# Output projection by Strassen's seven products instead of eight, with its weight sums made in place on VectorE

**Profiler page.** How to read it: one execution, slowest core, us unless ns; L and a number is a source line. 1 busy time by engine, 2 the same in 40 slices (tenths; PEclk the granted TensorE clock), 3 DMA queues, 4 the chain that set the end, 5 groups by cost and what they waited for, 6 DMA issues and landing times.

```text
span 206.9 us, 2749 instructions; the slowest of 8 cores (205.0 to 206.9 us)
## 1 busy us (share of the span) xinstructions
PE 198.7 (96%) x1010; PEld 166.8 (81%) x1010; DVE 144.7 (70%) x250; ACT 116.2 (56%) x218; POOL 46.5 (22%) x44
## 2 busy tenths in 40 slices
PE   7899999999999999999999999999999999999970
PEld 6599888988888878888888888788888788888860
DVE  0678398999988998697599979849624835452423
ACT  4368374738999459935995774395305561411120
POOL 1003000005900900402039926666000000000000
PEclk9999999999999999999999999999999999999996
DMA  5999798296050860000852205891058202323203
GB/s 107 272 286 295 232 306 286 55 276 207 2 105 6 218 182 0 0 3 13 209 183 51 55 2 104 204 235 68 0 78 226 101 3 101 101 101 105 101 0 101
DMA packets 14428, 25.78 MB, mean 125 GB/s; under 512 B 1408, under 2 KB 4544, under 8 KB 14416
## 3 DMA queue, kind: packets, MB, share of 16 engines
q1 hardware_dynamic: 13840, 24.55, 42.9%
q0 software_dynamic: 288, 0.60, 1.7%
q10 hardware_dynamic: 288, 0.46, 0.7%
HBM read 22.99 MB, written 2.62 MB: 124 GB/s over the span
## 4 chain that ended last, share of the span: by engine, by line
PE 93%; DMA 3%; DVE 1%; SPq 0%; issue 0%; ACT 0%; DVEq 0%
PE wide L447 21%; PE proj_a L447 21%; PE proj_b L447 21%; PE wide L511 6%; PE wide L575 4%; PE pv L613 4%; PE pv L514 3%; DMA wq_raw<-in_w_in 3%; PE proj_a L511 2%; PE wide L514 2%; PE wide L491 2%; PE wide L441 2%; PE pv L447 1%; PE pv L441 1%; PE pv L495 1%; PE wide L495 1%
## 5 line engine op out<-in xcount | busy, mean ns | idle before, releaser
L447 PE MATMUL wide<-ring,yt 128*128 128x512 f32 (+1 forms) x216 | 44.7, 367 | 0.0
L447 PEld LDWEIGHTS wide<-ring,yt 128*128 128x128 f32 x216 | 37.2, 189 | 6.8 <-DVE ring L1035 0.3
L447 PE MATMUL proj_b<-ring,xt 128*128 128x512 f32 x144 | 35.6, 394 | 0.0
L1035 DVE TENSOR_TENSOR ring<-ring_raw,ring 128x1024 fp32r<-128x1024 f32 x24 | 29.8, 1260 | 8.1 <-ACT ring L698 7.9
L447 PE MATMUL proj_a<-ring,xt 128*128 128x512 f32 x144 | 35.2, 393 | 0.0
L447 PEld LDWEIGHTS proj_a<-ring,xt 128*128 128x128 f32 x144 | 26.6, 188 | 5.4
L447 PEld LDWEIGHTS proj_b<-ring,xt 128*128 128x128 f32 x144 | 26.5, 188 | 5.3
L698 ACT ACTIVATE ring<-ring_raw 128x1024 fp32r<-128x1024 f32 x24 | 24.4, 1051 | 7.9 <-DMA ring_raw<-in_w_out 7.8
L372 POOL TENSOR_SCALAR_AFFINE_SELECT probs_t<-probs_t 128x512 fp32r<-128x512 f32 x16 | 14.6, 931 | 38.5 <-ACT probs_t L698 35.1
L839 ACT ACTIVATE squares_out<-wide 128x512 f32<-128x512 f32 (+1 forms) x9 | 4.9, 548 | 27.1 <-PE wide L447 27.1
L511 PE MATMUL wide<-xt,wq 128*128 128x512 f32 x54 | 15.3, 392 | 0.0
(11 more groups left out here) (155 smaller groups left out, 338.9 us busy)
## 6 DMA issues: line engine op xcount, KB each, us to landing
ring_raw<-in_w_in SPq DMA_DIRECT2D x16, 512.0 KB, 7.2
ring_raw<-in_w_out SPq DMA_DIRECT2D x8, 512.0 KB, 6.4
wq_raw<-in_w_in SPq DMA_DIRECT2D x6, 384.0 KB, 11.7
xt_raw<-in_x_turned SPq DMA_DIRECT2D x7, 320.0 KB, 9.0
xs<-in_x_rows SPq DMA_DIRECT2D x4, 512.0 KB, 5.4
out<-xs SPq DMA_DIRECT2D x7, 256.0 KB, 2.7
wq_raw<-in_w_in SPq DMA_DIRECT2D x6, 128.0 KB, 6.3
ws_raw<-in_w_spatial SPq DMA_DIRECT2D x1, 512.0 KB, 15.2
```

Of the source, the lines that this page charges most:

```text
L447: ins = pe.matmul(target, stationary(part), moving(w), start=(first and part == 0 and w == 0), stop=(last and part == 1))
L1035: dve.tensor_tensor(ring_part(ring, g, i, 1), ring_part(ring_raw, g, i, 1), ring_part(ring, g, i, 0).bitcast(F32), ALU.subtract).then_inc( ...
```

**Old kernel.**

- time, median of 3 runs (lowest to highest): 208.18 us (207.59 to 208.59)
- profiled execution, span of the slowest core: 206.9 us (205.0 to 206.9 over the 8 cores)
- PE busy (weight loads beside it): 198.7 us, 96% (166.8 us, 81%)
- VectorE (DVE) busy: 144.7 us, 70%
- ScalarE (ACT) busy: 116.2 us, 56%
- GpSimd (POOL) busy: 46.5 us, 22%
- DMA: 25.78 MB, 125 GB/s
- chain that ended last: PE 93%, DMA 3%, DVE 1%

**Computes.**

```python
h = rms_norm(x, pre_g)
a_uv, a_z, q, k, v, b_z = jnp.split(h @ w_in, splits, axis=-1)
u, vv = jnp.split(jax.nn.gelu(a_uv), 2, axis=-1)
y_a = chunked_spatial_gating(u, vv, ln_g, ln_b, w_s, b_s) * jax.nn.silu(a_z)
y_b = sliding_window_sink_attention(q, k, v, sinks, rel_bias) * jax.nn.silu(b_z)
y = jnp.concatenate([y_a, y_b], axis=-1) @ w_out          # float32
return x + rms_norm(y, post_g)
```

**Patch.** The four blocks form two pairs (p = 0: blocks 0 and 1, p = 1: blocks 2 and 3). For each pair, the blocks' rows, the two halves of y's columns (branch B: `q_t`, branch A: the turned `u_act`) and the two halves of `w_out`'s rows and columns make 2 x 2 problems, which seven products (j = 1 to 7) solve. A product is 4 row tiles x 3 matmuls of 512 columns. Each weight factor serves p = 0 and p = 1. Four weight factors are sums of quarters of `w_out` (`sum_w`), three are quarters as they are; all seven are split. Four y factors of a pair are sums (`sum_factor`), three are not. Products are added up partly in PSUM, partly on VectorE (`sum_steps`, `sum_sums`, `sum_y`). Quarters are loaded by 1 MB each; two of them are loaded a second time, since their places are overwritten by sums. The first product is copied to SBUF by ScalarE (`copy_first`). `square_y` reads a piece of `y_gained` instead of its bank where the piece was summed there. Blocks are finished in the order 1, 3, 0, 2.

```diff
+        PRODUCTS = [(1, 0), (1, 1), (7, 0), (7, 1), (6, 0), (6, 1), (5, 0), (5, 1), (2, 0), (4, 0), (4, 1), (3, 0),
+                    (3, 1), (2, 1)]
+        W_QUARTERS = {(r, c): wo_rows[:, KH * (2 - r):KH * (3 - r), HALF * (c - 1):HALF * c]
+                      for r in (1, 2) for c in (1, 2)}
...
+        W_SUM_ORDER = (5, 7, 6, 4)
...
+        PIECES = [(1, HALF, D, (5, 0)), (3, HALF, D, (5, 1)), (0, 0, HALF, (2, 0)), (1, 0, HALF, (4, 0)),
+                  (3, 0, HALF, (4, 1)), (0, HALF, D, (3, 0)), (2, HALF, D, (3, 1)), (2, 0, HALF // 2, (2, 1)),
+                  (2, HALF // 2, HALF, (2, 1))]
+        FINISHED = PART_ORDER = (1, 3, 0, 2)
+        OUT_CHUNKS = [(t, a, e) for t in FINISHED for u, a, e, _ in PIECES if u == t]
         BESIDE = len(OUT_CHUNKS) - 2
+        DIRECT = (2, 8)
+        SUMMED = [o for o in range(len(PIECES)) if o not in DIRECT]
+        LAST_PIECE = {t: max(o for o, piece in enumerate(PIECES) if piece[0] == t) for t in FINISHED}
...
+            def load_w(place, quarter):
+                sp.dma_start(wo_raw[:, place], W_QUARTERS[quarter]).then_inc(wo_in[place], 16)
+            sp.wait_ge(w_used, PAIRS * ZB + 1)
+            load_w(6, (1, 1))
+            sp.wait_ge(w_used, PAIRS * ZB + 2)
+            load_w(7, (1, 2))
+            sp.wait_ge(w_used, PAIRS * ZB + 3)
+            load_w(4, (2, 2))
+            sp.wait_ge(attended, OWN)
+            for t in range(2):
+                sp.dma_start(xs[:, t, :], x_rows[t + 1]).then_inc(xs_in[t], 16)
+            sp.wait_ge(w_used, PAIRS * ZA + 3)
+            load_w(2, (2, 1))
+            sp.wait_ge(multiplied, nth(1, 1) + 1)
+            load_w(6, (2, 1))
+            sp.wait_ge(multiplied, nth(7, 1) + 1)
+            load_w(7, (2, 2))
+            sp.wait_ge(multiplied, nth(6, 1) + 1)
+            for t in range(2, OWN):
+                sp.dma_start(residual(t), x_rows[t + 1]).then_inc((late_in, xs_in[1])[t - 2], 16)
...
+            def multiply(j, p, target, columns, first):
+                for k in range(KH):
+                    if p == 0 and k % 2 == 0:
+                        wait_w_lo(pe, j, k // 2)
+                    for part, w in ((0, 0), (0, 1), (1, 0)):
+                        ins = pe.matmul(target, factor(j, p, part)[:, k, :], (w_hi, w_lo)[w][j][:, k, columns],
+                                        start=first and k == part == w == 0, stop=k == KH - 1 and part == 1,
+                                        skip_group_check=not first)
+                    if (j, p, k) == (1, 1, 1):
+                        turn_y(2)
+                        turn_y(3)
+                ins.then_inc(multiplied, 1)
+            def project_y():
+                whole = slice(0, HALF)
+                for j, p in PRODUCTS:
+                    wait_factor(pe, j, p)
+                    if j == 1:
+                        multiply(j, p, first_banks[p], whole, True)
+                    elif j == 7:
+                        if p == 1:
+                            pe.wait_ge(proj_read, OWN * ZA)
+                        multiply(j, p, step_banks[p], whole, True)
+                    elif j == 6:
+                        if p == 1:
+                            pe.wait_ge(proj_read, OWN * ZA)
+                        multiply(j, p, sum_banks[p], whole, True)
+                    elif j == 5:
+                        pe.wait_ge(sums_summed, p + 1)
+                        multiply(j, p, sum_banks[p], whole, False)
+                    elif j == 4:
+                        pe.wait_ge(steps_summed, p + 1)
+                        multiply(j, p, step_banks[p], whole, False)
+                    elif j == 3:
+                        pe.wait_ge(y_summed, p + 1)
+                        multiply(j, p, sum_banks[p], whole, False)
+                    else:
+                        pe.wait_ge(first_copied, p + 1)
+                        if p == 0:
+                            multiply(j, p, first_banks[p], whole, False)
+                        else:
+                            early, last = slice(0, HALF // 2), slice(HALF // 2, HALF)
+                            pe.wait_ge(y_summed, SUMMED.index(3) + 1)
+                            multiply(j, p, early_bank[:, early], early, True)
+                            multiply(j, p, first_banks[p][:, last], last, False)
...
-            at(116, turn_y, 0)
-            at(123, turn_y, 1)
+            at(118, turn_y, 0)
+            at(118, turn_y, 1)
...
+            def split_w(j):
+                if j == 1:
+                    wait_w_in(act, 6, 3)
+                    act.wait_ge(mixed, 4)
+                elif j == 7:
+                    act.wait_ge(b_gated, OWN)
+                elif j == 6:
+                    act.wait_ge(w_used, PAIRS * ZA + 1)
+                elif j == 5:
+                    act.wait_ge(w_used, PAIRS * ZA + 2)
+                elif j == 4:
+                    wait_w_lo(act, 6, 1)
+                elif j == 2:
+                    wait_w_in(act, 6, 4)
+                    act.wait_ge(multiplied, nth(1, 1) + 1)
                 else:
...
+                    wait_w_in(act, 7, 4)
+                    act.wait_ge(multiplied, nth(7, 1) + 1)
+                for c in range(2):
+                    tiles = slice(2 * c, 2 * c + 2)
+                    if j in W_SUM_ORDER:
+                        wait_w_summed(act, j, 1 if j == 4 else c)
+                    copy(w_hi[j][:, tiles, :], w_raw[j][:, tiles, :]).then_inc(wo_hi_set, 1)
+            def factor_hi(j, p):
+                if j == 1:
+                    act.wait_ge(b_gated, 2 * p + 1)
+                elif j in (2, 4):
+                    act.wait_ge(y_turned, 2 * p + (1 if j == 2 else 2))
+                else:
+                    wait_summed(act, j, p)
+                wait_place(act, j, p)
+                copy(factor(j, p, 0), unsplit(j, p)).then_inc(factor_hi_set, 1)
...
+            split_w(1)
             gate_silu()
             copy_attention(3)
-            split(WO, 0)
             leave(ZA, 0)
-            split(WO, 1)
-            split(WO, 2)
-            turned_hi(0, 1)
+            factor_hi(1, 0)
+            factor_hi(1, 1)
             leave(ZA, 1)
-            split(WO, 3)
-            turned_hi(0, 0)
-            turned_hi(1, 1)
+            split_w(7)
+            factor_hi(7, 0)
+            factor_hi(7, 1)
             leave(ZA, 2)
-            split(WO + 1, 0)
-            turned_hi(1, 0)
-            split(WO + 1, 1)
+            factor_hi(2, 0)
+            factor_hi(4, 0)
+            split_w(6)
+            factor_hi(5, 0)
+            factor_hi(6, 0)
+            factor_hi(3, 0)
+            split_w(5)
             leave(ZA, 3)
-            split(WO + 1, 2)
-            split(WO + 1, 3)
-            for o, (t, a, e) in enumerate(OUT_CHUNKS):
+            copy_first(0)
+            factor_hi(4, 1)
+            factor_hi(2, 1)
+            factor_hi(5, 1)
+            factor_hi(6, 1)
+            copy_first(1)
+            factor_hi(3, 1)
+            split_w(2)
+            split_w(4)
+            split_w(3)
+            for o in range(len(PIECES)):
                 square_y(o)
-                if e == D and t + 2 < OWN:
-                    turned_hi(t + 2, 1)
-                    turned_hi(t + 2, 0)
...
+            def sum_w(j, half):
+                if half == 0:
+                    if j == 5:
+                        wait_w_in(dve, 6, 3)
+                        wait_w_in(dve, 7, 3)
+                        dve.wait_ge(w_used, PAIRS * (ZB + 1))
+                    elif j == 7:
+                        wait_w_in(dve, 4, 3)
+                        wait_w_summed(dve, 5, 1)
+                    elif j == 6:
+                        wait_w_summed(dve, 7, 1)
+                    else:
+                        wait_w_in(dve, 2, 3)
+                        wait_w_summed(dve, 6, 1)
+                tiles = slice(2 * half, 2 * half + 2)
+                left, right = {5: (6, 7), 7: (4, 7), 6: (5, 4), 4: (4, 2)}[j]
+                dve.tensor_tensor(w_raw[j][:, tiles, :], wo_raw[:, left, tiles, :], wo_raw[:, right, tiles, :],
+                                  ALU.add).then_inc(wo_summed, 1)
+            def split_w(j):
+                for c in range(2):
+                    tiles = slice(2 * c, 2 * c + 2)
+                    wait_w_hi(dve, j, c)
+                    if j == 1 and c == 0:
+                        wait_w_summed(dve, 5, 1)
+                    if j == 5 and c == 0:
+                        wait_w_summed(dve, 6, 1)
+                    if j == 6 and c == 0:
+                        dve.wait_ge(w_used, PAIRS * (ZA + 1))
+                    dve.tensor_tensor(w_lo[j][:, tiles, :], w_raw[j][:, tiles, :], w_hi[j][:, tiles, :].bitcast(F32),
+                                      ALU.subtract).then_inc(wo_lo_set, 1)
+            def sum_factor(j, p):
+                a, b = 2 * p, 2 * p + 1
+                wait_place(dve, j, p)
+                target = factor_raw(j, p)
```

(190 more changed lines are left out.)

180 lines of the change are left out of this document (116 added, 64 removed).

**Estimate beforehand.** TensorE set the pace before; VectorE's added work was to make it wait and lengthen the end. Tenth product at 185.4 us plus a 23 us end gives 208, plus 5 backlog 213; predicted 214 us, range 207 to 220.

**After the run.** New time over old: 1.0222, so slower.

The changed kernel takes 212.9 us, the kernel before 208.2 us. The ratio is 1.0222, 95% interval 1.0187 to 1.0257: slower by 2.2%, or 4.6 us by the ratio. In four of the six executions of the changed kernel, the profiled one among them, two of the eight cores ran at a granted clock of about 0.847 and took about 227 us; the times and ratios in this document leave such executions out, so that 212.9 us rests on two.

What follows compares the result with a forecast made beforehand.

Steps and rivals of the forecast that it cites:

- TensorE is spared 24 matmuls: Output projection: 168 matmuls of 512 columns instead of the equal of 192, sparing TensorE 24 x 0.208 = 5.0 us.
- The 0.208 us: Output projection: forecast time of one matmul, from 48 matmuls filling each 10.00 us at full granted clock.
- VectorE gets 34.5 us more: VectorE: half sums and weight splits cost 17.6 us, 24.5 operations of 128x512 cost 16.9 us; busy 82 of 87 us.
- TensorE's backlog: TensorE waits for weight splits, freed banks and the gated activations behind them; put at 5 us.
- the waits for weight splits: TensorE was to wait for VectorE's weight splits, as one part of the 5 us backlog.
- The loads of 1 MB: First weight sum waits for two 1 MB loads, third for another, last attention block behind; earlier 512 KB loads took 6.4 us.
- The end: After the tenth product: VectorE 13 us for three blocks, about 6.5 for the last, store 3.3; 23 us in all.
- The square on ScalarE: In each block's chain at the end, between the sum into y and gain to store: 0.8 us, an estimate.
- The tenth product: TensorE, spared 5.0 us and four products before its end of about 200.4, ends the tenth at 185.4 us.
- The four products behind it: TensorE's last four products, after the tenth, put at 10.0 us.
- The forecast's 208 us for a kernel without any backlog: Whole span: even without TensorE's backlog it would be 208 us, against 206.9 before.
- The other side: Fixed order keeps VectorE ahead, block chains overlap TensorE; the 5.0 us come through, time 203.5 us; faster given 0.15.

**Why the prediction was right.**

The main cause: the seven products take 5.4 us of matmuls off TensorE, but put 31 us on VectorE (144.8 to 175.9 us busy on core 2), whose work runs in one fixed order. VectorE made TensorE wait 4.6 us in the output projection, which undid most of the saving, and the part behind the last matmul grew from 6.6 to 11.7 us, 3.3 of them waits of VectorE for ScalarE that another order fills. With the eight half sums of weights left out (about 9 us of VectorE's work) and all else but two waits kept, TensorE's waits vanished and the time was level with the kernel before (ratio 0.9992, 0.998 to 1.0005).

- TensorE is spared 24 matmuls, said to be 5.0 us: right in kind, too small. The 0.208 us was 10 us divided by 48 instructions, of which four were short transposes of 0.09 us and some lay only in part in those 10 us. A product of 12 matmuls takes 2.72 us, 0.227 us each, which makes 5.4 us.
- VectorE gets 34.5 us more: right in size, a tenth too large. Its busy time went up by 31.1 us on core 2 (144.8 to 175.9). An operation of 128x512 takes 0.68 us, and of 128x1024 1.22 us, both with float32 operands; back to back they start 0.60 and 1.13 us apart, so a sum of durations overstates a full queue by about a tenth.
- The page VectorE: DVE Perf Modes of the Trainium skill (section The TRN2 errata) gives a float32 sum of two tensors (N+151)/0.96 ns, which is 691 ns at 512 elements and, by an estimate from that formula, 1224 at 1024. The rows of this case agree, with 0.68 and 1.22 us. Its section The perf-mode tier table lists `tensor_tensor` in float32 at one element a cycle and no faster; the trace agrees, as 512 further elements cost 0.53 us (1.13 less 0.60), 0.97 of them in a nanosecond, where the formula has 0.96.
- TensorE's backlog, put at 5 us: right in size, though the 5 us had no working behind them, so that the number is so close is in part luck. TensorE's waits came to 4.6 us. All of them lay ahead of the tenth of the fourteen products, as assumed: for the gated activation of block 3 (2.5 us) and for sums of products (most of the rest), as the forecast said in part; the waits for weight splits that it also named are in no row. One part of them was not work but order: ScalarE's activation of the last ZA tile stood behind three copies of y factors and a weight split, and VectorE idled 2.0 us for it. Moved forward, it took 1.5 us off the time (211.35 us).
- The loads of 1 MB, said to hold the first weight sum, the third one and the last attention block behind them: right, and small. The three took 6.7, 8.5 and 9.0 us to land, where the median of the 512 KB loads was 4.6 on the same core. VectorE idled 0.5 us until the second had landed (134.2 us) and 0.61 us for the third, and reached the last attention block at 138.8 us instead of 136.5. The output projection still began on time (154.69 us against 154.53), but the chain that ended last leads through the third load, and in the execution in which that load took 10.9 us, every row of VectorE from 147 us to block 1's sum stood 0.7 us later.
- The end, said to be 23 us from the tenth product (the one that completes block 1): right as a sum, 22.9 us (187.6 to 210.5). But its inside was different. The square on ScalarE, put at 0.8 us, took 0.63 and 0.19 for the read of its sum. Five of ScalarE's answers (four squares and one root) cost VectorE 0.79 us of idleness each, one more 0.57; the root was not in the forecast, and the first root stands behind a table load of 1.28 us. The page ScalarE: Activation LUTs of the Trainium skill (section What ACT_TABLE_LOAD costs) gives 1283 ns for the load; the trace agrees with 1.28 us, but the 1380 ns of drain that it adds are not seen here, where the root starts 0.02 us after the load's end.
- The tenth product was set at 185.4 us before the backlog; it ended at 187.6 with a backlog of 4.6. The four products behind it were priced at 10.0 us (by the 0.208 us that was too small) and take 11.2 (three of 2.72 and one of 3.03 in two halves), the forecast started from core 1, 0.9 us behind core 2, and the saving was 0.4 us larger and the backlog 0.4 us smaller than put. These add up to 2.9 us, which is what the forecast's terms (185.4 + 5 + 23 = 213.4 us, rounded to 213) are over the 210.5 of the trace. The time, 214 predicted, was 212.9. The forecast's 208 us for a kernel without any backlog was over by about as much: with the weight sums left out TensorE had no waits, and the span was 205.2 us.
- The other side, put at 203.5 us (208.2 less 5.0 is 203.2) if VectorE kept ahead and the ends overlapped: with the weight sums left out, the sums into y issued ahead of each block's finish, and the activation moved forward, the kernel took 205.3 us (ratio 0.9843, 0.9823 to 0.9863). So most of the saving is there: 3.3 us of 5.4, and 1.8 of the rest went to the end, where 8.4 us stay behind the last matmul instead of 6.6. With all work kept and only the two orders changed, the ratio was 0.9972 (0.9952 to 0.9993): order alone buys back the whole loss of 2.2%, and hardly more.

**What to carry to other kernels.**

A transform that trades matmuls for sums must be paid by the engine that makes the sums. Add up that engine's work over the stretch that the change acts on, in its program order and with its waits, not over the whole kernel: VectorE was busy for 84% of core 2's span after the change, and still the limit in the last 50 us. And when results of a product pass through a second and a third engine before the store, issue the next block's first step before the last step of this one, so that the round trip is filled: here that alone was worth 3.3 us of the 19.9 from block 1's sum to the last operation.

**What the hardware showed that was not expected.**

Beside GpSimd's products of two tensors, VectorE's sums of two tensors take longer, even tiny ones. In the kernel without weight sums the reduced sums (16 elements for each partition) took 1.05 and 1.26 us while GpSimd multiplied (135.7 to 141.4 us), and 0.25 us for two of them after that:

```profile
137.22 1.05 DVE L1457 TENSOR_TENSOR wo_raw<-wo_raw 128x16 f32<-128x16 f32 x1 [3.43 <-DMA wo_raw<-in_w_out]
...
140.21 1.26 DVE L1457 TENSOR_TENSOR wo_raw<-wo_raw 128x16 f32<-128x16 f32 x1
...
146.68 0.25 DVE L1457 TENSOR_TENSOR wo_raw<-wo_raw 128x16 f32<-128x16 f32 x2
```

So the delay is not in proportion to the operation; it looks like a wait for a turn, though no run moved the two engines' work apart to show it. The page Advanced Engine Details and Errata of the Trainium skill (section VectorE Performance Modes) says that VectorE's second SBUF port is shared with GpSimd and that two-port modes and GpSimd block each other; these rows show such a delay for plain sums of two SBUF operands. The first row shows as well that the third quarter of `w_out` landed at 137.2 us, as in the changed kernel, and that VectorE, with its sums gone, waited 3.43 us for it.

A wait of TensorE can be followed by a lower granted clock, on some cores and not on others. In the changed kernel, core 4 (first, around the wait before block 3's transposes) and core 2 (second, after it):

```profile
158.00:162.00 4.00, 1.84 (x13) 1.45 (x12) 1.96 (x4) 2.94 (x4) 0.00 (x0) 1.00 0.13 50
162.00:166.00 4.00, 4.00 (x13) 3.10 (x12) 3.83 (x5) 2.24 (x4) 0.00 (x0) 0.57 0.02 4
```

```profile
162.00:166.00 4.00, 4.00 (x20) 3.37 (x21) 3.93 (x5) 1.72 (x4) 0.00 (x0) 1.00 0.02 4
```

On core 4 the granted clock was 0.57 of full speed between 162 and 166 us, mostly the lower of the two levels (1.2 GHz), and TensorE's rows hold 13 instructions there against 20 on core 2, which stayed at the upper level (2.4 GHz). Yet the two spans are 210.0 and 210.5 us: core 4 began the first of the two products j = 5 later than core 2 (175.86 against 175.22 us) but the second one earlier (178.81 against 179.33), with 0.2 us of waiting in between where core 2 had 1.4. So TensorE slowed for some microseconds and lost no time by it at the second product, which is one more sign that VectorE set the pace. Before the change the granted clock was 1.00 in this stretch on every core looked at (0 to 5).
